# First linear attention: the forget gate's tile evicted by plain copies, its sigmoid in one later pass

### What is the reference?

```python
def hgrn2_mixer(p, lb, gain, s0):
    q = jax.nn.silu(p[..., :hk].astype(jnp.float32)).reshape(B, T, HG_H, HG_DK)
    f = lb + (1.0 - lb) * jax.nn.sigmoid(p[..., hk:2 * hk].astype(jnp.float32))
    ...
    o, S = chunk_gla(q, 1.0 - f, i, jnp.log(f), s0)
    o = rmsnorm(o, gain) * jax.nn.sigmoid(og.astype(jnp.float32))
```

### Which lines change?

For layer 0 the f tile is evicted by copies, as the v tile is. A new helper `open_gate` on ScalarE takes the sigmoid over the whole tile in place: for head 0 behind the tile's eviction, for each later head behind the square root that ends the eight steps of the head before. `forget` on VectorE waits for it by a new semaphore. The second linear attention keeps its instructions.

```diff
+        sig_ready = sem("sig_ready")
...
                 elif u == 1:
-                    out = act.activation((kT if gla else fT)[:, cols], m.PS[:, (pos * 3 + c) % 2, 0:CH],
-                                         ACT.Copy if gla else ACT.Sigmoid)
+                    out = act.activation((kT if gla else fT)[:, cols], m.PS[:, (pos * 3 + c) % 2, 0:CH], ACT.Copy)
...
+            def open_gate(h):
+
+                evacuated(act, h, ORDER.index(1))
+                act.activation(fT, fT, ACT.Sigmoid).then_inc(sig_ready, 1)
...
                 act.activation(SSQ[:, 0:QT], SSQ[:, 0:QT], ACT.Sqrt, bias=EPS, scale=1.0 / V).then_inc(sq_ready, 1)
+                if more and not gla:
+                    open_gate(h + 1)
...
             for pos in range(NEARLY):
                 evac_then(0, pos, (0, pos + 1))
+                if pos == 0 and not gla:
+                    open_gate(0)
...
             def forget(h):
 
-                evacuated(dve, h, ORDER.index(1))
+                dve.wait_ge(sig_ready, h + 1 + ONE)
                 dve.tensor_scalar(fT, fT, m.LB[:, 1, ds(h, 1)], m.LB[:, 0, ds(h, 1)], ALU.mult, ALU.add)\
                    .then_inc(kf_ready, 1)
```

### What did one profiled run look like?

How to read it: one execution, slowest core, us unless ns; L and a number is a source line. 1 busy time by engine, 2 the same in 40 slices (tenths; PEclk the granted TensorE clock), 3 DMA queues, 4 the chain that set the end, 5 groups by cost and what they waited for, 6 DMA issues and landing times. The chain is left out here.

```text
span 3875.4 us, 63600 instructions
## 1 busy us (share of the span) xinstructions
PE 3420.7 (88%) x22223; PEld 3257.8 (84%) x22223; DVE 1393.6 (36%) x2069; ACT 1372.0 (35%) x2233; POOL 1513.8 (39%) x972
## 2 busy tenths in 40 slices
PE   6968886998379996999999998899996999999998
PEld 6957775898078885999999998888884999999998
DVE  4054441001105555543333332154335533333342
ACT  2135552000015553344343442334432344343442
POOL 3320001432413332266666665123221256666664
PEclk9868886899579998999999999999998999999999
DMA  2400001885311101144444443110111134444444
GB/s 77 142 7 1 1 0 59 274 262 172 82 33 34 33 28 72 55 138 133 136 141 146 140 152 104 50 35 32 50 45 66 61 128 134 140 137 136 134 154 128
DMA packets 161198, 373.16 MB, mean 96 GB/s; under 512 B 22490, under 2 KB 81178, under 8 KB 159468
## 3 DMA queue, kind: packets, MB, share of 16 engines
q1 hardware_dynamic: 119852, 310.97, 25.0%
q10 hardware_dynamic: 29440, 32.78, 2.6%
q0 software_dynamic: 11776, 27.80, 2.2%
HBM read 352.76 MB, written 22.89 MB: 97 GB/s over the span
## 5 line engine op out<-in xcount | busy, mean ns | idle before, releaser
L510 POOL TENSOR_TENSOR back_WL<-back_RAW,back_WH 128x1024 fp32r<-128x1024 f32 (+1 forms) x408 | 956.3, 2350 | 684.6 <-ACT back_WH L622 683.4
L560 PE MATMUL PS<-back_TH,back_WH 128*128 128x344 f32 x2112 | 679.9, 322 | 16.9 <-DVE back_TL L731 16.9
L560 PE MATMUL PS<-back_TL,back_WH 128*128 128x344 f32 x2112 | 677.7, 321 | 0.0
L560 PE MATMUL PS<-back_TH,back_WL 128*128 128x344 f32 x2112 | 677.4, 321 | 0.0
L622 ACT ACTIVATE back_WH<-back_RAW 128x1024 fp32r<-128x1024 f32 (+1 forms) x408 | 421.7, 1034 | 521.3 <-DMA back_RAW<-in_w 357.5
L560 PEld LDWEIGHTS PS<-back_TH,back_WH 128*128 128x128 f32 x2112 | 400.4, 190 | 18.6 <-issue 10.3
L560 PEld LDWEIGHTS PS<-back_TL,back_WH 128*128 128x128 f32 x2112 | 400.5, 190 | 0.0
L560 PEld LDWEIGHTS PS<-back_TH,back_WL 128*128 128x128 f32 x2112 | 400.3, 190 | 0.0
L776 DVE TENSOR_TENSOR back_HL<-back_TMP,back_HH 128x344 f32 x132 | 322.8, 2446 | 127.4 <-ACT back_HH L635 127.4
L1117 PE MATMUL PS<-layer_XH,layer_WH 128*128 128x344 f32 x960 | 334.2, 348 | 30.5 <-POOL layer_WL L1066 26.8
L560 PE MATMUL PS<-back_HH,back_WH 128*128 128x344 f32 x1056 | 338.4, 320 | 0.0
(11 more groups left out here) (391 smaller groups left out, 6054.0 us busy)
## 6 DMA issues: line engine op xcount, KB each, us to landing
back_RAW<-in_w SPq DMA_DIRECT2D x360, 512.0 KB, 3.3
layer_AR<-in_cmp POOLq DMA_DIRECT2D x192, 128.0 KB, 4.3
layer_AR<-in_cmp SPq DMA_DIRECT2D x192, 128.0 KB, 4.2
back_RAW<-in_w SPq DMA_DIRECT2D x48, 384.0 KB, 3.1
layer_AR<-in_cmp ACTq DMA_DIRECT2D x128, 128.0 KB, 4.1
layer_WR<-in_w_even SPq DMA_DIRECT2D x54, 256.0 KB, 2.7
layer_WR<-in_w_odd SPq DMA_DIRECT2D x50, 256.0 KB, 2.8
XT<-in_xT SPq DMA_DIRECT2D x4, 1032.0 KB, 7.9
```

What stands on the lines that cost most here:

```text
L510: pool.tensor_tensor(lo, raw, hi.bitcast(F32), ALU.subtract).then_inc(wl_ready, 1)
L560: mm = pe.matmul(m.PS[:, bank, 0:CH], wgt[:, t % RING, w], tok[:, k0 + k], start=(k0 + k + n == 0), stop=(last and n == 2 and k == kt - 1))
```

### How long did it take before?

| what | value |
|---|---|
| time, median of 3 (lowest to highest) | 3870.53 us (3868.08 to 3882.81) |
| time of the profiled execution | 3876.97 us |
| its span | 3875.4 us |
| TensorE busy, mean granted clock | 3420.7 us (88%), 0.924 |
| ScalarE busy | 1372.0 us (35%) |
| VectorE busy | 1393.6 us (36%) |
| GpSimd busy | 1513.8 us (39%) |
| heads 0, 1 and 2 of the first linear attention, one head to the next | about 96 us each |
| TensorE busy and granted clock, 1204 to 1213 us (steps 4 and 5 of head 0) | 7.03 of 9.0 us, 1.00 |
| TensorE busy and granted clock, 1213 to 1219 us | 6.0 of 6.0 us, 1.00 |

### Did it help?

Change in run time: -0.21%.

| | before | after |
|---|---|---|
| time, median of 22 runs each (lowest to highest) | 3870.88 us (3861.8 to 3882.81) | 3864.38 us (3852.55 to 3872.43) |
| ratio, 95% interval | | 0.9979 (0.997 to 0.9987) |
| time of the profiled execution; its span | 3876.97; 3875.4 us | 3865.64; 3864.1 us |
| ScalarE busy | 1372.0 us | 1355.7 us |
| mask multiply of step 2 to that of step 5, heads 0, 1, 2 | 24.76, 24.77, 24.78 us | 21.55, 21.55, 21.54 us |

A forecast was written before the change was run, and what follows sets the result against it. The prediction took each loop step to last as long as the ring from score products over mask multiply, state and outputs to the next products. 9.5 - 3.0 = 6.5 us gained, 3870.5 - 6.5 = 3864 us, range 3857 to 3872.

The forecast's parts named there:

- The way of the gain: First linear attention, heads followed by another: sigmoid table loads leave steps 1 to 3, shortening the loop; 9.5 us in all.
- its two terms: First linear attention: 9.5 us gained in the steps of three heads, 3.0 us lost to the added passes behind them.
- The gain was sized from a neighbouring step: Mask multiply of step 2 to step 5: 24.76 us becomes three steps at 7.20 us, 21.60 us; 3.16 us per head.
- The delay of the gate's multiply: Closing of each of three heads: load and pass end at 1237.65 us, moving the forget gate's multiply back by 0.95 us.
- this delay shows in every head: Closings of three heads: nearly all the delay reaches the sample states' update and TensorE; 1.0 us per head, 3 us in all.
- Head 0's pass was free: Before head 0's steps: its sigmoid pass falls into a wait for projection products and costs nothing.
- The prediction's strongest rival: Steps keep their length, pass and load delay the closing by 2.3 us in full; about 3877 us, no separate chance given.

### Why was the prediction right?

The forecast was 3864 us, within 3857 to 3872; the measured median is 3864.38 us. The way of the gain was forecast rightly, and so were its two terms in the main. That the median came within 0.4 us is luck: the changed kernel's 22 runs spread from 3852.55 to 3872.43 us, the gain by the ratio is 8.1 us (5.0 to 11.6), and one term of the sum was off in a way that is told below.

**The main cause.** The kernel gained because six table loads per head, 1.28 us each, left the one stretch of ScalarE's order that the steps of the recurrence wait for: from the eviction of a step's output to the next exponential. (A head has an opening, eight steps numbered 0 to 7, and a closing. In the closing VectorE's gate multiply and its update of the sample states stand ahead of TensorE's products for the samples.) In each of three heads the three affected steps went from 24.76 us to 21.55 us, 3.2 us per head and 9.67 us in all. With the copies kept and only the loads put back at the same place (behind each copy, by a sigmoid of one column), the three steps took 25.05 us and the kernel 3873.4 us, beside 3873.32 us for the kernel before on that chip. With the same loads moved behind the exponential, where ScalarE waits for TensorE, the steps took 21.56 us and the kernel 3865.47 us. The link is a wait of TensorE: the product for the state update writes into a PSUM bank that the next exponential reads, and in three heads it waited nine times for that exponential, its weight loads 9.8 us in all; after the change it never does.

**The gain was sized from a neighbouring step, and held.** The prediction said that the three steps would shrink to the 7.20 us of the next step, which already evicted with a copy: 3.16 us per head. The trace has 3.21, 3.22 and 3.24 us. It said that the 23 us taken off ScalarE would not come back as such; the removed loads are 18 of 1.283 us, 23.1 us, of which 9.67 us showed. The rest fell into waits: a step that needed both loads grew by 0.5, 0.8 or 1.9 us for 2.57 us of loads, and TensorE has other products ahead of the state update, so that ScalarE may be late by a part of them before anyone waits.

**The delay of the gate's multiply was in the right place, and somewhat larger.** The prediction said that the pass of 1032 columns with its load ends 0.95 us later than the gate's multiply used to start; its own numbers (1237.65 and 1236.73 us) give 0.92. The pass took 1066 ns for the 1.06 us taken from the logarithm's row. The gate's multiply moved from 8.45 to 9.64 us behind the last step's mask multiply, 1.19 us: the pass ended at 1232.73 + 1.07 = 1233.80 us, and VectorE started 0.23 us after that, a handover that the sum had left out.

**What did not hold is that this delay shows in every head.** The prediction let nearly all of it show three times, 3 us in all. It shows only where TensorE is there to wait for it. In six traces with three closings each, TensorE's weight loads for the sample states' outputs started 12.10 to 12.11 us behind the last mask multiply in three closings without the pass, and 13.27 to 13.32 us behind it in nine closings with the pass. In the six others, three without and three with the pass, they started 13.62 to 13.65 us behind it and waited for nothing. What tells the six from the twelve is TensorE's granted clock over the 12 us behind the mask multiply: 0.86 in each of the six, 1.00 in each of the twelve. So the pass costs 1.2 us in a closing that starts at full clock (1.00) and nothing in a closing where the clock has made TensorE late.

In the profiled pair, step 7 to the next head's step 0 grew by 2.25, 0.76 and 1.07 us, and only the last, where the granted clock of the first 12 us was 1.00 both times, is the pass alone: TensorE's idle time ahead of those outputs rose from 0.22 to 1.40 us there. With the pass left out altogether, two of the three closings were late, and these stretches took 47.46 and 47.59 us, as long as with it (47.50 and 47.45 us). With the pass added to the kernel before and nothing removed, the kernel took 3875.01 us against 3873.32 us (ratio 1.0011, 1.0 to 1.0022); with the removal alone and no pass it took 3861.14 us.

**The sum from the rows.** The steps give 9.67 us, and each closing at full clock takes 1.2 us back: 6.1 us are left if all three are, 7.3 us if two are, 9.7 us if none is. The medians are 6.5 us apart and the ratio stands for 8.1 us; neither is sharp enough to choose. The two profiled spans are 11.3 us apart, and that is not the change's alone: behind the first linear attention nothing of the program differs, yet from its last mask multiply to the end the two executions differ by 4.7 us (2360.2 and 2355.5 us).

**Head 0's pass was free**, as forecast: it lies in the wait for projection products, and from the third eviction of head 0's f tile to the first mask multiply passed 47.26 us (1129.34 to 1176.60), where 47.24 us passed before (1130.08 to 1177.32).

**The way to the other side did not come about.** The prediction's strongest rival needed steps that something else holds at their length and a pass that delays the closing in full, 3877 us. The steps were held by nothing else down to 7.2 us, and of the 2.36 us of load and pass 1.46 us run beside VectorE's reciprocal and norm multiply (1231.45 to 1232.91 us).

The Trainium skill, in "ScalarE: Activation LUTs", section "What ACT_TABLE_LOAD costs", gives a load of about 1283 ns and a drain of about 1380 ns, 2.66 us for each switch to a different set. The trace agrees with the load, 1283 ns in every row; of the drain it shows nothing: with the loads put back, the copy ended at 1204.93 us, the load began at 1204.95, the small sigmoid ran from 1206.24 to 1206.44, and the next load began at 1206.46. A switch costs 1.29 us here, and the measurement decides. In the same page, section "Table sets: the hidden batching unit", stands the rule to batch activations by table set. By that rule the change is right, and the traces agree for loads between output and next exponential (21.55 us against 25.05 us for three steps); with the loads put into ScalarE's waits behind the exponential, unbatched switches cost the steps nothing (21.56 us).

### What carries over to other kernels?

Price a table load by where it stands in the order of its engine, not by its length: between the event that the loop waits for and the next exponential 2.57 us of loads cost 0.5 to 1.9 us a step, and in the wait behind the exponential, where the engine still waited 1.60 us after them, they cost nothing. A neighbouring step that already runs in the new form is a better measure of the gain than the busy time taken away. When work is gathered into one pass behind a loop, look at who is first in line behind it, and add the handover (0.23 us here) to its length; then ask whether the engine at the end of that line is always there in time, since a delay costs nothing where it comes late itself.

### What did the runs show of the hardware?

TensorE's granted clock moved a head's closing and opening by as much as the change's cost did. In the closing of head 0, two stretches of 3 us that begin 6.0 us behind the last mask multiply (busy of PE, PEld, DVE, ACT, POOL with counts, then PEclk, DMA share, GB/s), the first before and the second after:

```profile
1234.28:1237.28 3.00, 3.00 (x20) 2.88 (x20) 1.90 (x3) 1.02 (x2) 0.32 (x1) 1.00 0.64 195
1230.39:1233.39 3.00, 3.00 (x16) 2.88 (x16) 1.43 (x2) 2.96 (x4) 0.32 (x1) 0.74 0.63 199
```

In the second the clock falls to its lower level, 1.2 GHz, and the projection products of 344 columns follow each other by 0.29 us in place of 0.16. The work ahead of it was the same in both: in the 15 us ahead of each stretch TensorE was busy for 14.25 us at a granted clock of 1.00. Closings like the second, in which TensorE came late, were three of six without the pass and three of twelve with it in the six traces; from so few it can't be told whether the change moves how often they come.

In the openings of heads 0 and 1 TensorE waits 3.8 to 3.9 us for the logarithm, in that of head 2 3.5 us. The 4 us behind that wait in head 0, before and after:

```profile
1253.01:1257.01 4.00, 4.00 (x18) 4.00 (x19) 1.38 (x2) 2.48 (x3) 0.00 (x0) 0.57 0.15 58
1250.65:1254.65 4.00, 4.00 (x16) 4.00 (x17) 1.38 (x2) 2.48 (x3) 0.00 (x0) 0.50 0.17 66
```

In the next 4 us the granted clock was 1.00 before and 0.87 after. The wait is 3.85 us both times, but after the change the clock fell while TensorE still waited (0.50 from 1249 us on, and it went on at 1250.65 us), and before the change only as it went on (1.00 up to 1253 us, 0.56 in the next). From the logarithm's start to step 0 passed 21.63 us before and 22.35 us after, and in six traces 21.46 to 22.84 us in heads 0 and 1. What decides when the clock falls and how long it stays low was not tested.
